# Routing found tile by tile, gates applied as diagonal matrices in the last stage, and the small loads moved to the sync engine's queue

**Profile.** How to read it: one execution, slowest core, us unless ns; L and a number is a source line. 1 busy time by engine, 2 the same in 40 slices (tenths; PEclk the granted TensorE clock), 3 DMA queues, 4 the chain that set the end, 5 groups by cost and what they waited for, 6 DMA issues and landing times.

```text
span 1514.5 us, 21871 instructions
## 1 busy us (share of the span) xinstructions
PE 1247.7 (82%) x7520; PEld 706.3 (47%) x7521; DVE 500.3 (33%) x907; ACT 297.3 (20%) x739; POOL 195.8 (13%) x208
## 2 busy tenths in 40 slices
PE   2999999999998999999973899799785776997700
PEld 1645557776765566666852334244232332333300
DVE  3170025656663333333337021122111111111167
ACT  0112125554452011111220111111010110110100
POOL 1050100000000000000000211111111111110058
PEclk9999999999999999999985899899898898998855
DMA  9321012000033100000374399999999999998372
GB/s 343 120 98 56 0 30 49 1 2 1 1 87 121 72 14 29 28 29 28 115 270 159 146 353 408 356 392 392 346 403 408 381 390 374 376 386 331 110 295 97
DMA packets 88605, 287.71 MB, mean 190 GB/s; under 512 B 16256, under 2 KB 18688, under 8 KB 87424
## 3 DMA queue, kind: packets, MB, share of 16 engines
q1 hardware_dynamic: 74048, 265.76, 46.2%
q0 software_dynamic: 9504, 16.80, 3.0%
q10 hardware_dynamic: 4896, 2.71, 0.6%
HBM read 271.34 MB, written 29.88 MB: 199 GB/s over the span
## 4 chain that ended last, share of the span: by engine, by line
PE 79%; issue 8%; DVE 5%; POOL 2%; ACTq 2%; ACT 2%; DMA 1%; POOLq 0%; DVEq 0%; SPq 0%
PE psS L1615 13%; PE psS L1465 11%; PE psS L1301 7%; PE psS L1676 6%; PE psS L1594 5%; PE psS L1356 4%; PE psM L1527 4%; PE psT L1387 3%; PE psS L1659 2%; PE psT L1577 2%; PE psS L1607 2%; PE psT L1231 2%; PE psM L1413 2%; PE psS L1343 2%; PE psN L1434 1%
## 5 line engine op out<-in xcount | busy, mean ns | idle before, releaser
L1615 PE MATMUL psS<-w_gu,xgT 128*64 128x512 f32 x832 | 197.0, 625 | 28.5 <-issue 28.5
L1615 PEld LDWEIGHTS psS<-w_gu,xgT 128*64 128x64 f32 x832 | 62.5, 144 | 147.6 <-issue 147.6
L523 POOL TENSOR_TENSOR rstd<-var,neghalf 128x1 f32<-128x1 f32 x32 | 46.5, 1453 | 652.6 <-DVE var L850 652.6
L1465 PE MATMUL psS<-w_o,yT 128*128 128x512 f32 x256 | 115.1, 606 | 3.7 <-DMA w_o<-in_w_o 3.7
L1301 PE MATMUL psS<-hT,w_in_sb 128*128 128x512 f32 x256 | 113.2, 604 | 1.5 <-ACT hT L651 1.5
L1676 PE MATMUL psS<-w_dn,actT 128*64 128x512 f32 x416 | 95.3, 599 | 0.1
L1594 PE MATMUL psS<-w_gu,xgT 128*32 128x256 f32 x1152 | 78.8, 430 | 19.0 <-issue 18.9
L1301 PEld LDWEIGHTS psS<-hT,w_in_sb 128*128 128x128 f32 x256 | 49.4, 194 | 62.7 <-issue 60.7
L1465 PEld LDWEIGHTS psS<-w_o,yT 128*128 128x128 f32 x256 | 49.0, 195 | 61.3 <-issue 61.2
L1356 PE MATMUL psS<-kcat,qcat 128*128 128x512 f32 (+3 forms) x192 | 71.6, 499 | 0.0
L1161 DVE TENSOR_SCALAR ye<-psS,tab_y 32x256 f32<-32x256 f32 x72 | 34.5, 480 | 97.3 <-PE psS L1676 66.3
(11 more groups left out here) (299 smaller groups left out, 1717.8 us busy)
## 6 DMA issues: line engine op xcount, KB each, us to landing
w_gu<-in_w_gate_up SPq DMA_DIRECT2D x66, 2048.0 KB, 24.2
w_dn<-in_w_down SPq DMA_DIRECT2D x33, 2048.0 KB, 18.7
h_scratch<-hring SPq DMA_DIRECT2D x16, 512.0 KB, 3.1
pair<-expert_rows_scratch SPq DMA_DIRECT2D x8, 1024.0 KB, 11.7
hring<-h_scratch SPq DMA_DIRECT2D x12, 512.0 KB, 4.2
hring<-in_x SPq DMA_DIRECT2D x8, 512.0 KB, 8.9
w_in_sb<-in_w_in SPq DMA_DIRECT2D x1, 2560.0 KB, 25.3
w_mk_sb<-in_w_mk SPq DMA_DIRECT2D x1, 2048.0 KB, 15.7
```

The lines of the kernel that those rows point to most:

```text
L523: nc.gpsimd.tensor_tensor(rstd[:, n:n + 1], var[:, n:n + 1], neghalf[:, 0:1], ALU.pow).then_inc(rstd_ready, 1)
L1465: ins = mm(bank(4 + c), stationary(k), weights(k, slice(c * 512, (c + 1) * 512)), start=(k == 0), stop=(k == steps - 1))
L1615: ins = mm(bank(2 + c)[c * HALF_P:(c + 1) * HALF_P, :], xgT[s][:, k, 0:HALF_P], w_gu[w][:, k, c * 512:(c + 1) * 512], start=(k == 0), stop ...
```

**Starting point.**

- time, median of 3 (range): 1514.21 us (1513.46 to 1515.96)
- the profiled execution, its own time: 1516.36 us
- its span: 1514.5 us
- PE, DVE, ACT, POOL busy: 82%, 33%, 20%, 13%
- 0 to 34 us: PE busy: 3.92 us
- load of w_mk: issued at, landing after: 1.20 us, 15.7 us
- 794 to 838 us (routing): PE, DVE busy: 15.30, 30.15 us
- 838 to 1440 us (items): PE busy, DMA share: 500.12 us, 0.90
- 1440 us to the end: PE, DVE, POOL busy: 0, 49.90, 51.60 us

**Task.**

```python
def hybrid_layer(x):                     # 1024 tokens, width 1024
    h = layer_norm(x)
    h = LN1(alpha*h + [MLA(h) || sliding_window(h)] @ w_o)
    h = LN2(alpha*h + cross_attention(h, mem))        # 256 memory tokens
    h = LN3(alpha*h + moe(h))

def moe(xt):
    g_prob, g_idx = top_k(softmax(xt @ w_group + b_group), 1)      # 4 groups
    sel = (xt @ w_expert + b_expert)[the 8 experts of group g_idx]
    e_prob, e_local = top_k(softmax(sel), 2)
    gates = g_prob * e_prob / sum(e_prob)
    # the 2048 (token, choice) rows are sorted by expert, 32 experts, in blocks of 128 rows
    gate, up = split(rows @ w_gate_up[e]);  y = (silu(gate) * up) @ w_down[e]
    return sum over the 2 choices of gates * y
```

**Patch.**

- Twelve small loads leave ScalarE's stream for SyncE's, behind the projection weights, and the second tile of x is loaded ahead of w_mv.
- In the tile stage VectorE now picks the experts of one tile per step (`route`), counts rows (`count_before`), and marks rows (`mark_rows`). TensorE ranks each tile (`rank`) and fills its part of the table (`fill_table`) right behind the logits of the next tiles. Every item below 32 is simply expert number i with its first 128 rows; items beyond 32 are worked out between the first items (`find_more_items`, `mark_more_items`, `finish_more_items`).
- The gates are found between the first items, as 16 diagonal matrices. The results are scattered without gates; in the last stage TensorE multiplies the pairs by the diagonals and sums them in PSUM, ScalarE scales by the inverse deviation, and VectorE and GpSimd do one whole-tile operation less each per tile.

```diff
             sp.dma_start(hring[:, 0, :] ...)                      # now both x tiles 0 and 1 ahead of w_mv
...
+            sp.dma_start(wuq...); wukv; gq; gkv; pos_all; pos_t; rope_f; inv_b; sink    (behind w_in)
-            actq.dma_start(wuq...); wukv; gq; gkv; pos_all; pos_t; rope_f; inv_b; sink
...
 PE, tile stage:
                     for k in range(KC):
                         ins = mm(psN[:, 0:ROUTE], h2T[:, k, :], w_route[:, k, :], start=(k == 0), stop=(k == KC - 1))
+                    if j:
+                        ins = rank(j - 1)
+                    if j >= 2:
+                        ins = fill_table(j - 2, psN[:, ROUTE + N_EXP:ROUTE + 2 * N_EXP], True, True)
                     ins.then_inc(r_full, 1)
...
+            def rank(j):
+                pe.wait_ge(oh_ready, j + 1)
+                if j:
+                    pe.wait_ge(before_ready, j)
+                    mm(psN[:, ROUTE:ROUTE + N_EXP], ones[:, :], before[:, j - 1, :], start=True, stop=False)
+                for k in range(TOP_K):
+                    ins = mm(psN[:, ROUTE:ROUTE + N_EXP], tri[:, :], oh[:, j, k, :], start=(k == 0 and j == 0), stop=(k == TOP_K - 1))
+                return ins
+            def fill_table(j, out, first, last):
+                pe.wait_ge(mark_ready, j + 1)
+                for k in range(TOP_K):
+                    ins = mm(out, mark[:, j % 2, k, :], oh[:, j, k, :], start=(first and k == 0), stop=(last and k == TOP_K - 1))
+                return ins
...
 DVE, tile stage:
+                route_step(s - 4)     # route(j), count_before(j), mark_rows(j - 1), one add into table_acc
...
 DVE, after the last tile (replaces the routing of all tiles):
+            dve.wait_ge(rank_full, 1)
+            mark_rows(NT - 1, psN[:, ROUTE:ROUTE + N_EXP])
+            dve.wait_ge(table_full, 1)
+            settle(V.scalar_tensor_tensor(table[:, 0:N_EXP, 1], psM[:, 0:N_EXP], float(NO_ROW), table_acc[:, :], ALU.add, ALU.add))
+            V.tensor_scalar(table[:, 0:N_EXP, 0], table[:, 0:N_EXP, 1], 1, None, ALU.logical_shift_right).then_inc(table_ready, 1)
...
 DVE, among the items:
             activated(0, 0, kind_of(0))
+            find_more_items()
+            activated(1, 1, kind_of(1))
+            results(0, 0, kind_of(0), 0)
+            mark_more_items()
+            activated(0, 2, kind_of(2))
+            results(1, 1, kind_of(1), 0)
+            finish_more_items()
+            find_gates()
...
-                    V.tensor_scalar(ye[s][:, 0:512], bank(4), gate, None, ALU.mult)
+                    V.tensor_copy(ye[s][:, 0:512], bank(4))
...
 the last stage, PE (new), DVE, ACT (new), per tile t:
+                for c in range(2):
+                    for k in range(TOP_K):
+                        ins = mm(psS[:, t % 2, c * 512:(c + 1) * 512], gate_diag[:, TOP_K * t + k, :], pair[t][:, k, c * 512:(c + 1) * 512], start=(k == 0), stop=(k == TOP_K - 1))
+                V.scalar_tensor_tensor(h, h, ALPHA, psS[:, t % 2, :], ALU.mult, ALU.add).then_inc(added, 1)
...
+                V.scalar_tensor_tensor(h, h, mv[:, r, 0:1], g_psum, ALU.subtract, ALU.mult).then_inc(centred, 1)
+                nc.scalar.activation(h2_at(t), h2_at(t), ACT.Copy, scale=rstd[:, n:n + 1]).then_inc(scaled, 1)
-                    nc.gpsimd.tensor_tensor(h2_at(t), h2_at(t), pair[t][:, 1, :], ALU.add).then_inc(both_added, 1)
-                    settle(V.tensor_scalar(h, h, mv[:, n % 2, 0:1], rstd[:, n:n + 1], ALU.subtract, ALU.mult))
-                    V.tensor_tensor(h, h, g_psum, ALU.mult).then_inc(scaled, 1)
```

More of the change, by code:

```diff
@@ L54 @@
 MASKED = -1e30
-NO_ROW = 1 << 20
+NO_ROW = 4096
+MORE = MAX_ITEMS - N_EXP
 IN_COLS = Q_LORA + KV_LORA + ROPE + (SWA_HEADS + 2 * SWA_KV) * SWA_DIM
@@ L240, in scratch @@
             return at(name, shape, off, dt)
[L242 to L248, removed]
@@ new lines, in build_program @@
+        assert small_at[0] <= 166
+        more_row, gate_diag = at("more_row", [P, NT * TOP_K, P], 117), at("gate_diag", [P, NT * TOP_K, P], 117)
+        more_item = at("more_item", [P, NT * TOP_K, MORE], 82.5)
+        small_at[0] = 201.0
+        nblk, nblk_f, incl, first_more, row_end = (scratch(n, [P, N_EXP]) for n in (
+            "nblk", "nblk_f", "incl", "first_more", "row_end"))
+        item_cmp, item_sum, item_cols = scratch("item_cmp", [P, 3, N_EXP]), scratch("item_sum", [P, 4]), scratch("item_cols", [P, 2])
@@ L260, in build_program @@
+        first_of_more, row_base, of_more = (scratch(n, [P, N_EXP]) for n in ("first_of_more", "row_base", "of_more"))
+        posd, more_no, later, gates = (scratch(n, [P, NT, TOP_K]) for n in ("posd", "more_no", "later", "gates"))
+        posi, gprob, share = scratch("posi", [P, NT, TOP_K], I32), scratch("gprob", [P, NT]), scratch("share", [P, NT])
+        assert small_at[0] <= 204
         small_at[0] = 204.0
@@ L388, in _ @@
             sp.dma_start(w_mk[:, :, :], ktile(a["w_mk"])).then_inc(ld_mk, 16)
-            sp.dma_start(hring[:, 0, :], a["x"][0:P, :]).then_inc(ld_x[0], 16)
+            for j in range(2):
+                sp.dma_start(hring[:, j, :], a["x"][j * P:(j + 1) * P, :]).then_inc(ld_x[j], 16)
             sp.dma_start(w_mv[:, :, :], ktile(a["w_mv"])).then_inc(ld_mv, 16)
-            for j in range(1, 4):
+            for j in range(2, 4):
                 sp.dma_start(hring[:, j, :], a["x"][j * P:(j + 1) * P, :]).then_inc(ld_x[j], 16)
@@ L484, in _, with reload, reload_more @@
             load_down(2, 2)
+            def reload(s, e, read_gate_up, read_down):
+                sp.wait_ge(gu_full, read_gate_up)
+                load_gate_up(s, e)
+                sp.wait_ge(y_full, read_down)
+                load_down(s, e)
+            with sp.Fori(1, N_EXP // 3) as r:
+                for s in range(3):
+                    reload(s, r * 3 + s, r * 3 + (s - 2), r * 6 + (2 * s - 4))
+            for i in range(N_EXP // 3 * 3, N_EXP):
+                reload(i % 3, i, i - 2, 2 * i - 4)
             sp.wait_ge(items_ready, 1)
             n_items = sp.value_load(n_items_t[0:1, 0:1], min_val=N_EXP, max_val=MAX_ITEMS)
[L488 to L495, removed]
+            def reload_more(r, t):
+                i = r * 3 + (N_EXP + t)
+                with sp.If(i < n_items):
+                    e = sp.value_load(item_exp[0:1, bass.ds(i, 1)], min_val=0, max_val=N_EXP - 1)
+                    reload((N_EXP + t) % 3, e, r * 3 + (N_EXP + t - 2), r * 6 + 2 * (N_EXP + t - 2))
+                    if t < 2:
+                        reload_more(r, t + 1)
+            with sp.Fori(0, -(-MORE // 3)) as r:
+                reload_more(r, 0)
             sp.wait_ge(gu_full, n_items)
@@ L550, in _ @@
                 rsqrt_of_variance(key)
-            pool.wait_ge(items_ready, 1)
+            for s in range(4):
+                pool.wait_ge(st_h2[s], 32)
             for s in range(2):
@@ L601, in _ @@
                 scatter(s, 0)
-            with pool.Fori(1, MAX_ITEMS // 2) as r:
+            with pool.Fori(1, N_EXP // 2 - 2) as r:
+                for s in range(2):
+                    gather(s, r * 2 + (s + 4), r + 2)
+                    places(s, r * 2 + s, r)
+                    scatter(s, r)
+            pool.wait_ge(items_ready, 1)
+            pool.wait_ge(more_ready, 1)
+            n_items = pool.value_load(n_items_t[0:1, 0:1], min_val=N_EXP, max_val=MAX_ITEMS)
+            with pool.Fori(N_EXP // 2 - 2, MAX_ITEMS // 2) as r:
                 with pool.If(r * 2 < n_items):
@@ L615, in _ @@
             pool.sem_inc(rows_done, 1)
-            for t in range(NT + 2):
+            for t in range(NT + 1):
                 if t < NT:
-                    pool.wait_ge(first_added, t + 1)
-                    nc.gpsimd.tensor_tensor(h2_at(t), h2_at(t), pair[t][:, 1, :], ALU.add).then_inc(both_added, 1)
[L621 to L625, removed]
+                    rsqrt_of_variance(("out", t))
+                if t:
+                    pool.wait_ge(scaled, t)
+                    nc.gpsimd.tensor_tensor(h2_at(t - 1), h2_at(t - 1), gb3[:, 1, :], ALU.add).then_inc(out_ready, 1)
         @block.scalar
@@ L756, in _ @@
                     actq.wait_ge(r_full, j + 1)
-                    nc.scalar.copy(logits[:, j, :], psN[:, 0:ROUTE]).then_inc(r_ready, 1)
+                    n = ROUTE + N_EXP * min(j, 2)
+                    nc.scalar.copy(routed[:, j % 2, 0:n], psN[:, 0:n]).then_inc(r_ready, 1)
                 j = s - 2
@@ new lines, in glu @@
+            def glu(s, i, more):
+                kind = actq.value_load(item_kind[0:1, bass.ds(i, 1)], min_val=0, max_val=WHOLE)
+                with actq.If((kind & THIRD_QUARTER) > 0):
+                    actq.wait_ge(gu_full, i + 1)
+                    nc.scalar.activation(gate_q[HALF_P:P, :], bank(3)[0:HALF_P, 0:2 * P], ACT.Silu)
+                with actq.If((kind & WHOLE) > 0):
+                    actq.wait_ge(gu_full, i + 1)
+                    nc.scalar.activation(gate_s[:, :], bank(2), ACT.Silu).then_inc(silu_done, 1)
```

(144 more changed lines are left out.)

360 lines of the change are left out of this document (153 added, 207 removed).

**Effect.** Faster: a run takes 2.4% less time than it did.

The changed kernel took 1480.16 us (median of 4 runs, 1476.90 to 1481.85) against 1513.84 us before (median of 4 runs, 1508.77 to 1515.96): ratio 0.9764, 95% interval 0.9744 to 0.9784. The forecast was 1469 us with a range up to 1480 us, so the median stands at the upper edge of the range, and of the 45 us forecast 34 came.

A forecast was written before the change was run, and what follows sets the result against it. The prediction took TensorE to bound the kernel up to the routing, the weight stream the items, and short chains three places. Gains of 17 + 20 + 8 = 45 us gave 1469 us, range 1459 to 1480.

The forecast's parts named there:

- Start: Before the input projection: without the load issues ScalarE's copy follows the transposes, w_mk's landing ends last; gain 17 us.
- Routing: Between last logits and table: one tile's routing, about 9 us, stays of 35.7; 27 less 7 us, net gain 20.
- VectorE's part of the routing: In the tile stage: VectorE's 5 us a tile fall where it is idle, so they cost nothing.
- The items: Weight stream paces the items and starts earlier, keeping the gain; late items' 4 or 5 us of TensorE hide under it.
- Last stage: From first add to last multiply: VectorE and GpSimd set the pace, one whole-tile operation less on each; gain 8 us.
- VectorE's pace: In the last stage: 4.8 us a tile estimated, from 6.5 us before.
- TensorE at half clock for all tiles: Last stage at about 7 us a tile, taking back 16 us; part of the slower case, about 1525 us, chance 0.02.

**Why the prediction was nearly right in time and wrong on the items.**

**Main cause of the measured outcome.** The kernel is 34 us faster because three waits of TensorE became shorter: for ScalarE's copies at the start (18.9 us), for the routing (18.6 us net) and for the last stage (14.2 us). With the start's loads alone put back as they were the kernel took 1498.4 us in place of 1480.2, so the start is worth 18.2 us in the total. The shares of the routing and of the last stage are read from the traces; no run took either back alone. The sum of 51.7 us was cut to 34.5 us by the items, which took 617.3 us in place of 600.1.

The forecast was 1469 us, at most 1480, and 1480.2 came. That it came so near is in part luck: the start and the last stage gave 8.1 us more than forecast, and without that the loss at the items would have put it near 1488 us.

**Start: right.** The prediction had the landing of w_mk, the weights of the memory keys, at about 16.9 us as the new end of the wait, and 17 us gained. It landed sooner, and the product began at 14.42 us in place of 33.99.

**Routing: right, with one small miss.** It had 27 us gained on the routing of all tiles, less 7 us for the small products of it that now stand between each tile's others. 27.6 and 6.7 us were measured, and VectorE's part of the routing, 5 us a tile by the forecast, cost nothing visible. Missed were 2.4 us: the first rows are there 9.3 us behind the table where it was 6.9. Their gather now runs beside the weight transfers (DMA share 0.89 in place of 0.42) and takes 7.5 us from issue to landing where it took 4.5.

**The items: wrong.** The failed step is "The weight stream starts as much earlier, so the gain is kept through the items; the late items' 4 or 5 us of TensorE hide under that stream". It took a DMA share of 0.90 for the limit, by the rule that a transfer share near one sets the pace of a stretch; that rule fails here. For each of the items 3 to 32 the gate and up weights had landed before their first product, 4.7 us before it at the closest and 19 at the last item. TensorE paces the items, with its products and its stalls, and new work there is paid in full. With the 16 small products that place the late items (those beyond 32) done three times over, the next item came 9.4 us later and the items took 19.2 us more; the kernel took 1505.0 us, 25 us more. Part of those 25 us came where nothing had been added, and why is open. With 12 items in TensorE's loop body in place of 6 the kernel took 1465.4 us, 14.8 us less, and the same weights came at 350 GB/s in place of 340.

**What the 17.2 us are.** 12 us are lost at item 2: 5.3 us of small products, TensorE's wait for their result, its entry into the loop, and a large product of 9.59 us in place of 7.09 at half clock. In the kernel with the start's loads put back, whose item code is the changed kernel's, the loss by the end of item 2 was again 12.2 us and the items took 615.3. With the late items' work moved to item 0 the kernel took 1474.3 us, 5.9 us less, and the items 4.9 us less, but the intervals of the two times overlap, so that gain is not shown. The other 5 us are the rest of a sum that moves both ways. TensorE's loop now begins at item 2, so it jumps back ahead of items 8, 14, 20, 26 and 32, where it was 6, 12, 18, 24 and 30, and idles at each. The changed kernel is behind by 0.6 us at the end of item 7, by 29.2 at item 23 and by 14.0 at item 30. The last item, now behind a jump, adds 3.1: two idle stretches of 7.08 and 4.92 us stand around its turn; before, there was one of 9.29. Why the jumps between cost more or less each time is open.

**Last stage: right mechanism, mis-sized term.** 8 us were forecast, 14.2 measured. The term is VectorE's pace, put at 4.8 us a tile and measured at 4.07; over 8 tiles that is 5.8 of the 6.2 us. VectorE no longer runs slower beside GpSimd: its whole-tile operations, each with an operand in PSUM now, take 1.21 to 1.27 us, also while GpSimd's addition runs (1445.21 to 1447.58 us), where before those without an operand in PSUM took 1.7 to 2.3 us at such times. The forecast named no such effect. It feared TensorE at half clock for all tiles; that came for the first tile's sum only, which took 6.4 us where later ones took 3.7.

**What to carry to other kernels.**

A DMA share near one doesn't say that the stream sets the pace: compare when a buffer was issued and lands with when it is first used. Work moved off an exposed place into an engine's busy stretch costs its own time there, the wait for its result, and at times slower products behind it; price all three, or place it where that engine waits anyway. Long loop bodies have a price where they jump back, so see on which iteration the jumps fall, and try a longer body.

**What the runs showed of the hardware.**

- Each jump back of TensorE's loop over the items left it idle in two or three stretches (6.59 and 3.69 us at item 6 before the change; in all, 5.7 to 10.4 us before and 8.3 to 12.0 after), and at half clock the large product behind it took up to 9.7 us in place of 7.1. With the jump at item 8 taken out by a longer loop body, item 8 ended 10.3 us earlier. In the first idle stretch the queue that carries instructions moved two packets of 16 KB (0.03 MB), with the DMA engines over 90% busy with weights; with the jump taken out at item 8, the same place had one packet and 1.4 us idle. The Trainium skill, page "Runtime: NRT & Kernel Launch", section "Instruction fetch mechanics", says that a taken branch out of the window of fetched pages stalls the engine until the target page has come by DMA. The idle stretches at the jumps agree with it. That instruction fetch causes them is not shown: such packets also move where there is no jump (three from 930 to 944 us after the change, with no long idle stretch), and whether the two are TensorE's own was inferred from their time.
- Sixteen small products of 16 columns took 4.75 us, while the granted clock fell to half (1.2 GHz) in the middle of them (856.2 us); behind item 0 the same ones took 3.75 us at full clock. Three times as many took 16.28 us: the clock fell 4.8 us after their start and came back only 2.8 us into the large product behind them. They kept TensorE busy without keeping its clock.
- VectorE's operations with both operands in SBUF stretched beside GpSimd's additions (1.22 to 2.1 and 2.3 us before), and those with one operand in PSUM did not (1.22 us before, 1.21 us after). The Trainium skill, page "SBUF — State Buffer", section "Who interferes with whom", says that a VectorE operation with two SBUF inputs and a GpSimd operation that reads SBUF exclude each other on a shared pair of ports. The traces agree.
